# A decoder step on one core: the second prompt attention turned by diagonal products, with the diagonals on GpSimd

**Profiler page.** The page is one execution under the profiler, slowest core; times in us unless marked ns, Lnnn a source line. Parts: engine busy times, 40 slices in busy tenths (PEclk is TensorE's granted clock), DMA queues, the critical chain, the costliest instruction groups (busy, mean ns, idle before and its releaser), DMA issues.

```text
span 2033.4 us, 23246 instructions
## 1 busy us (share of the span) xinstructions
PE 1813.6 (89%) x8906; PEld 1521.7 (75%) x8906; DVE 611.9 (30%) x1458; ACT 228.0 (11%) x687; POOL 278.0 (14%) x346
## 2 busy tenths in 40 slices
PE   5999999799998969999999979899997644799997
PEld 4888777688998858888888868777775422588885
DVE  3111111354111024555444424244444420222002
ACT  0010101242110000000000000232222210000000
POOL 0000000222101003332333310000003324000000
PEclk8899999698555587999999989755558766899998
DMA  4699999400323286898888859800005557466441
GB/s 161 229 394 391 398 393 392 172 1 8 125 94 125 93 285 212 331 331 330 331 332 331 328 179 340 324 0 1 1 1 167 173 166 240 166 248 207 144 146 40
DMA packets 180926, 423.43 MB, mean 208 GB/s; under 512 B 13208, under 2 KB 154824, under 8 KB 178008
## 3 DMA queue, kind: packets, MB, share of 16 engines
q1 hardware_dynamic: 147992, 327.49, 43.5%
q0 software_dynamic: 25712, 84.25, 13.0%
q10 hardware_dynamic: 7120, 10.32, 1.6%
HBM read 413.88 MB, written 192.48 MB: 298 GB/s over the span
## 4 chain that ended last, share of the span: by engine, by line
PE 79%; DMA 6%; DVE 6%; issue 4%; POOLq 2%; ACTq 1%; ACT 1%; POOL 1%; SPq 0%; DVEq 0%
PE bank L574 21%; PE bank L731 6%; PE bank L744 6%; PE bank L815 6%; PE bank L617 5%; PE bank L709 4%; PE bank L662 4%; PE bank L688 4%; DMA wring<-a_w_in 3%; PE bank L762 3%; PE bank L765 3%; PE bank L769 3%; PE bank L888 2%; PE bank L875 2%; DMA a_win_sample<-oT 2%
## 5 line engine op out<-in xcount | busy, mean ns | idle before, releaser
L574 PE MATMUL bank<-hT,wring 128*128 128x264 f32 (+1 forms) x2000 | 468.2, 390 | 12.7 <-DVE hT L1065 7.9
L574 PEld LDWEIGHTS bank<-hT,wring 128*128 128x128 f32 (+1 forms) x2000 | 378.6, 192 | 80.7 <-DVE hT L1065 8.3
L512 POOL DMA_INDIRECT cring<-cache_b_kv,keyrow x128 | 126.7, 990 | 246.4 <-PE bank L769 216.1
L375 POOL DMA_DIRECT2D cring<-cache_b_kv x128 | 70.0, 547 | 490.3 <-issue 490.3
L617 PE MATMUL bank<-ident,turned 128*128 128x128 f32 (+1 forms) x544 | 114.3, 367 | 19.1 <-ACT turned L1582 18.6
L662 PE MATMUL bank<-ident,cring 128*128 128x128 f32 x512 | 104.5, 358 | 29.1 <-DVE bias L343 14.7
L617 PEld LDWEIGHTS bank<-ident,turned 128*128 128x128 f32 (+1 forms) x544 | 85.6, 238 | 54.5 <-issue 38.5
L731 PE MATMUL bank<-hT,wring 128*128 128x264 f32 x512 | 116.2, 391 | 8.2 <-DVE hT L1065 8.2
L815 PE MATMUL bank<-area,wring 128*128 128x264 f32 x512 | 119.2, 386 | 0.2 <-issue 0.2
L731 PEld LDWEIGHTS bank<-hT,wring 128*128 128x128 f32 x512 | 98.6, 193 | 25.8 <-issue 8.6
L662 PEld LDWEIGHTS bank<-ident,cring 128*128 128x128 f32 x512 | 84.4, 199 | 44.1 <-issue 22.3
(11 more groups left out here) (271 smaller groups left out, 2054.7 us busy)
## 6 DMA issues: line engine op xcount, KB each, us to landing
a_win_sample<-cache_a_win SPq DMA_DIRECT2D x64, 2047.0 KB, 17.5
wring<-a_w_in SPq DMA_DIRECT2D x36, 1024.0 KB, 17.9
wring<-mlp_w_up SPq DMA_DIRECT2D x32, 1024.0 KB, 5.3
wring<-mlp_w_down SPq DMA_DIRECT2D x32, 1024.0 KB, 5.1
a_win_sample<-cache_a_win SPq DMA_DIRECT2D x16, 2044.0 KB, 12.6
cring<-cache_a_win POOLq DMA_DIRECT2D x48, 512.0 KB, 5.7
cring<-cache_b_kv POOLq DMA_DIRECT2D x128, 128.0 KB, 3.2
cring<-cache_b_kv SPq DMA_DIRECT2D x128, 128.0 KB, 3.1
```

Source lines behind the costliest of these rows:

```text
L375: eng.dma_start(cring[:, i % NC, j * GW:(j + 1) * GW], src).then_inc(landed_sem[i % NC], 16)
L512: pool.indirect_dma_start(out=land[:, s4, u * 512:(u + 1) * 512], out_offset=None, in_=rows, in_offset=bass.IndirectOffsetOnAxis(ap=keyrow ...
L574: mm = pe.matmul(bk[half][0:width, 0:R], wring[:, blk % NW, c, half * P:half * P + width], rhs[:, c, :], start=(c == 0), stop=(c == DC - 1))
```

**Timings so far.**

| | us |
|---|---|
| three runs | 2026.72, 2031.74, 2030.8 |
| median | 2030.8 |
| profiled execution | 2035.07 |
| its span | 2033.4 |
| TensorE busy | 1813.6 (89%) |
| VectorE, ScalarE, GpSimd busy | 611.9, 228.0, 278.0 |
| mean granted clock of TensorE | 0.83 of full speed |

**Task.**

```python
logit_c = einsum('bqgrd,bngd->bqgrn', qg, kc) * ATTN_SCALE + bias_c
p_c = masked_softmax(logit_c, dist_c >= 0)
o_c = einsum('bqgrn,bngd->bqgrd', p_c, vc)
...
o_s = ...   # selected blocks: with 256 prompt tokens, all of them
o_w = ...   # window of 512: all causal tokens
gate = sigmoid(...)  # (query, head, 3)
o = gate[..., 0:1] * o_c + gate[..., 1:2] * o_s + gate[..., 2:3] * o_w
```

**Change tried.** It rewrites the second prompt attention and what stands before it.

- The blocks of b_w_in come in the order 4 to 10, then 0 to 3: keys and values, gates, then the queries. The gates' turn, the hidden layer, the samples' gates and the second product of the compressed rows stand between query tiles.
- The bias is stored divided by the scale (one more GpSimd operation over 128x4096, and another form of the 15-key bias). VectorE then makes -(score + bias) * scale and its minimum with one instruction a branch (tensor_tensor_reduce, which is issued with a read of its accumulator), and ScalarE takes exp(-x + minimum).
- The factors are made before the turn. GpSimd writes the three diagonals of a unit, identity times factor, with one TENSOR_TENSOR over 128x384. The turn multiplies by these, so turned probabilities come already weighted.
- The value product has values stationary (64 columns) and turned probabilities moving (128 columns); the three branches add up in one PSUM group, which gives the output as features. VectorE copies it to its place, and there is no turn_out.
- Scores are made two units ahead (three buffers for the logits, where there were two). The turned probabilities and the diagonals lie where the projection's input was.
- GpSimd's loads of the samples' second half wait in its list behind the 32 diagonals. The samples' query with its zeros (qz) is made after the attention.

```diff
+B_ORDER = (4, 5, 6, 7, 8, 9, 10, 0, 1, 2, 3)
...
+            nc.gpsimd.tensor_scalar(bias[:, :, :], bias[:, :, :], 1 / SCALE, None, ALU.mult).then_inc(S["mix_ready"], 1)
...
-            for i in range(2 * NB, len(items)):
+            load(2 * NB)
+            load(2 * NB + 1)
+            for u in range(2 * H):
+                pool.wait_ge(S["bfactor_ready"], u + 1)
+                if u >= 2:
+                    pool.wait_ge(S["probs_turned"], 2 * H + u - 1)
+                nc.gpsimd.tensor_tensor(DG[:, u % 2], ident[:, :].unsqueeze(1).broadcast_to([P, 3, P]),
+                                        rc2[:, 3 * (u % 4):3 * (u % 4) + 3].unsqueeze(2).broadcast_to([P, 3, P]), ALU.mult).then_inc(S["bdiag_ready"], 1)
+            for i in range(2 * NB + 2, len(items)):
                 load(i)
...
+                if i == 14:
+                    pe.wait_ge(S["gate_ready"], 1)
...
+                if i == 15:
+                    for k in range(2):
+                        for j in range(16):
+                            mm = pe.matmul(bk[4 + k][:, 0:60], w1[:, k, j // 8, j % 8, :], XTp[:, k, j % 8 // 2, j % 2, :, j // 8:j // 8 + CMP],
+                                           start=(j == 0), stop=(j == 15))
...
+            def turn_b(u):
+
+                n = u % 2 + 1
+                if u >= 2:
+                    pe.wait_ge(S["pt_ready"], U0 + u - 1)
+                pe.wait_ge(S["bdiag_ready"], u + 1)
+                L, dg = LB[:, u % 3, :], DG[:, u % 2]
+                b = bk[3] if n == 1 else bk[4]
+                pe.matmul(b[0:CMP, 0:P], L[:, 0:CMP], dg[:, 0, :], start=True, stop=True)
+                for j in range(2 * n):
+                    out = bk[5][:, 0:P] if j == 3 else b[:, (1 + j) * P:(2 + j) * P]
+                    mm = pe.matmul(out, L[:, 16 + j * P:16 + (j + 1) * P], dg[:, 1 + j // n, :], start=True, stop=True)
+                mm.then_inc(S["probs_turned"], 1)
...
-                o, pt = bk[6 + u % 2], PB[:, u % 2, :]
-                pe.matmul(o[:, 0:HD], pt[0:CMP, 0:P], vcP[0:CMP, g * HD:(g + 1) * HD], start=True, stop=True)
+                o, pt = bk[6 + u % 2][q0:q0 + HD, 0:P], PB[:, u % 2, :]
+                pe.matmul(o, vcP[0:CMP, g * HD:(g + 1) * HD], pt[0:CMP, 0:P], start=True, stop=False)
                 for k in range(2):
                     for j in range(n):
-                        mm = pe.matmul(o[:, (k + 1) * HD:(k + 2) * HD], pt[:, (1 + k * n + j) * P:(2 + k * n + j) * P],
-                                       kvrow[:, j, (3 + 2 * k) * GW + g * HD:(3 + 2 * k) * GW + (g + 1) * HD],
-                                       start=(j == 0), stop=(j == n - 1))
+                        mm = pe.matmul(o, kvrow[:, j, (3 + 2 * k) * GW + g * HD:(3 + 2 * k) * GW + (g + 1) * HD],
+                                       pt[:, (1 + k * n + j) * P:(2 + k * n + j) * P], start=False, stop=(k == 1 and j == n - 1))
...
             score_b(0)
+            score_b(1)
             for u in range(2 * H):
-                if u + 1 < 2 * H:
-                    score_b(u + 1)
-                n = 2 * (u % 2 + 1)
-                turn_probs((U0 + u, u), [CMP + 1] + [P] * n, LB[:, u % 2, :])
+                if u + 2 < 2 * H:
+                    score_b(u + 2)
+                turn_b(u)
                 if u:
                     pv_b(u - 1)
             pv_b(2 * H - 1)
+            pe.wait_ge(S["pt_ready"], 4 * H)
             pe.wait_ge(S["o_evac"], 4 * H)
-            turn_out(DC)
...
+                dve.tensor_tensor_reduce(L[:, 0:CMP], (bk[0] if qt == 0 else bk[2])[:, 0:CMP], bias_c[:, qt, h, :], -SCALE, 1e29,
+                                         ALU.add, ALU.min, mn[:, 0:1])
...
+            for u in range(2 * H):
+                if u + 1 < 2 * H:
+                    logits_b(u + 1)
+                weigh_b(u)
+                if u >= 2:
+                    out_b(u - 2)
...
+            exp_b(0)
             for u in range(2 * H):
...
+                if u + 1 < 2 * H:
+                    exp_b(u + 1)
+                pt_b(u)
```

More of the change, by code:

```diff
@@ L641, in _, with turn_out @@
             pv_a(2 * H - 1)
-            def turn_out(first):
+            def turn_out():
                 for c in range(DC):
-                    if c >= 2 or first:
-                        pe.wait_ge(S["ot_evac"], first + c - 1)
+                    if c >= 2:
+                        pe.wait_ge(S["ot_evac"], c - 1)
                     for rt in range(RT):
@@ L827, in _ @@
             held = None
[L828 to L854, removed]
-            mm.then_inc(S["hidp_done"], 1)
-            pe.wait_ge(S["hidp_ready"], 2)
@@ L1349, in _ @@
-            ins.then_inc(S["gate_diag"], 1)
-            dve.wait_ge(S["gateb_done"], 1)
-            dve.tensor_copy(gS.rearrange("p t k -> p (t k)"), bk[3][:, 0:6]).then_inc(S["gates_ready"], 1)
+                if i == 14:
+                    dve.wait_ge(S["gate_ready"], 1)
+                    dve.wait_ge(S["rows_turned"], 60)
+                    for st in range(NS):
+                        ins = dve.tensor_tensor(g48[:, st], cb[0:48, CB_48:CB_48 + 32].unsqueeze(1).broadcast_to([48, NJ, 32]),
+                                                gT[0:48, SEQ + NJ * st:SEQ + NJ * (st + 1)].unsqueeze(2).broadcast_to([48, NJ, 32]), ALU.mult)
+                    ins.then_inc(S["gate_diag"], 1)
@@ new lines, in _ @@
+                if i == 15:
+                    dve.wait_ge(S["gate_turned"], 1)
+                    dve.tensor_copy(grow.rearrange("p t h k -> p t (h k)"), bk[2][:, 0:96].rearrange("p (t n) -> p t n", t=RT)).then_inc(S["gates_ready"], 1)
+                if i == 18:
+                    dve.wait_ge(S["gateb_done"], 1)
+                    dve.tensor_copy(gS.rearrange("p t k -> p (t k)"), bk[3][:, 0:6]).then_inc(S["gates_ready"], 1)
+                    dve.wait_ge(S["kcp_done"], 1)
+                    for y in range(2):
+                        dve.tensor_copy(kcP[64 * y:64 * y + 64], bk[6][0:HD, 0:60])
+                    dve.tensor_copy(vcP[0:CMP, :], bk[7][0:CMP, 0:GW]).then_inc(S["kcp_ready"], 1)
@@ new lines, in _, with logits_b @@
+            U0 = 2 * H
+            def logits_b(u):
+                h, qt = u // 2, u % 2
+                n = (qt + 1) * P
+                dve.wait_ge(S["scores_done"], U0 + u + 1)
+                if u >= 3:
+                    dve.wait_ge(S["probs_turned"], U0 + u - 2)
+                L, mn = LB[:, u % 3, :], mx2[:, 3 * (u % 4):3 * (u % 4) + 3]
+                b, o = (bk[0], 16) if qt == 0 else (bk[1], 0)
+                dve.tensor_tensor_reduce(L[:, 0:CMP], (bk[0] if qt == 0 else bk[2])[:, 0:CMP], bias_c[:, qt, h, :], -SCALE, 1e29,
+                                         ALU.add, ALU.min, mn[:, 0:1])
+                for k in range(2):
+                    ins = dve.tensor_tensor_reduce(L[:, 16 + k * n:16 + (k + 1) * n], b[:, o + k * n:o + (k + 1) * n], bias[:, h, 256 - n:256],
+                                                   -SCALE, 1e29, ALU.add, ALU.min, mn[:, 1 + k:2 + k])
+                ins.then_inc(S["logits_read"], 1)
```

178 lines of the change are left out of this document (89 added, 89 removed).

**After the run.** The edit saved 4.1% of the run time.

| | before | changed |
|---|---|---|
| runs, us | 2026.72, 2031.74, 2030.8 | 1929.27, 1954.71, 1959.5 |
| median | 2030.8 | 1954.7 |
| profiled execution, its span | 2035.07, 2033.4 | 1929.27, 1927.6 |
| mean granted clock there | 0.83 | 0.88 |
| mean granted clock in the other runs | | 0.865, 0.866 |

The changed kernel is faster: ratio 0.9592, 95% interval 0.9469 to 0.9714. The interval leaves out executions over 1.5% above the kernel's fastest (here 1959.5, and it counts a fourth one of 1956.69); the medians in this text leave none out, since with this kernel such times turn out to be its own and not a disturbance. The forecast was 1920; the median missed it by 35, and the runs lie 30 us apart, where those of before lie 5 apart.

The account below looks back on a forecast made before the run. The prediction took TensorE at half clock in the second prompt attention as the bound. Gains 12 - 2 + 91.5 + 5 + 4.5 = 111 from 2035.1 gave 1924, as median 1920; range 1905 to 2018.

Parts of the forecast that it names:

- Full clock nearly throughout: Main case for the second prompt attention: TensorE at granted clock 1.00, 1905 to 1945 us, chance 0.62.
- the case that got 0.09: Mixed case in the second prompt attention: the clock comes back on the way, or falls and rises; 1945 to 2003 us.
- its term for the start: Start of the second prompt attention: TensorE idles some 2.4 us before the first turn, within 5 us added to the pairs.
- The rival: Second prompt attention: the clock stays at half after idle time at its start; gain 19, 2012 us, chance 0.24.
- Part 1: Stretch ahead of the second prompt attention: projecting keys and values first gains 12 us, less 2 for possible half clock.
- Part 2: Second prompt attention at full clock: 16 pairs of 6.4 us plus 5 make 107.5 against 198.95, gain 91.5.
- The chain of 5.5: Softmax work beside TensorE in the second attention: 5.5 us a pair, just inside TensorE's 6.4.
- on GpSimd at every other unit: Sign in the second attention: TensorE's waits, where any, would be on GpSimd's diagonal at every other unit.
- The diagonal: GpSimd's writing of a unit's diagonals: 1.0 us, bounds 0.8 and 2.0; at 2.0 GpSimd leads, 1936 us.
- The value product's 0.4 a pair: Second attention at half clock: streaming 128 columns of probabilities past 64 of values gains 0.4 us a pair.
- Part 3: Behind the second attention: no turning of the output gains 5 us, full clock up to the selected rows' first transposes 4.5.
- The rule against the change: Diagonals: the skill puts two-input elementwise work on VectorE, GpSimd about twice as slow; prediction's ratio 1.3, sum unaffected.

Follow-up runs that it names:

- e6: Kernel before with only the new order of b_w_in and the zero-padded query's wait moved behind the attention; median 2015.7 us, ratio 0.9933.
- e4: Changed kernel with the value products' operands exchanged back (64 columns of values stream) and the output left unturned; median 2014.1 us.
- e9: Kernel before with the new order of b_w_in and the new value product layout, without diagonals, old softmax steps; median 1969.5 us.
- e7: Changed kernel with the last query tile moved behind the first two units' scores, and each unit's diagonals written three times by GpSimd; median 1991.8 us.
- e12: Changed kernel with the last query tile behind the first two units' scores, each unit's diagonals written by three GpSimd instructions; median 1925.0 us.
- e5: Changed kernel with the value products' operands exchanged back, output unturned, and the last query tile behind the first two units' scores; median 1935.2 us.
- e1: Changed kernel run again with no edit; median 1963.3 us, six runs from 1943.1 to 1987.1.
- e3: Changed kernel with eight matmuls whose product nobody reads put before the first turn; median 1928.3 us.

**Why the prediction was right and where it was wrong.**

**Bound and mechanism: right.** The stage was bound by TensorE at half clock; nearly all of the gain is the clock's. e6 and e4 show that the new order alone (a gain of 11 us), or all but the layout (2014), leaves it at half but for a few us, e9 that order and layout together bring it back for most of the stage.

**Case: wrong.** "Full clock nearly throughout", with 0.62, happened in neither profile of the changed kernel. What happened is the case that got 0.09: it falls and comes back. The step of the forecast that failed is its term for the start: the idle time before the first turn (2.4 us, 1.78 measured) stands in the 5 us of the sum as time alone, and the half clock behind it at nothing. The clock was at half for 20.5 us in one profile and for 133 in the other. The rival named that fall, but its "Once down, the old stage never got it back in 200 us" let it last to the end, as if there were only those two ways. The rows that now stream through the value products were named there as a reason for the clock to stay. They don't keep it from falling at the start; in every profile of the new layout the clock, once back, was held until a wait of over 1 us (e7, e12) or the stage's end, where the old one held it for 3.4 us in e4 and for 65 in e5.

That 1954.7 lies in the range says little, as 1905 to 2018 holds nearly everything between the two cases; it lies in neither case's own band, but in "mixed", 1945 to 2003. And the profiled execution, 1929, in the main case's band, is luck: it is the fastest of all ten of the changed kernel, and the clock had fallen in it too. How soon the clock returns differs between executions of one kernel, and the forecast had no term for that.

**Terms**, against the profiled execution:

- Part 1, 12 less 2: measured 12.2. The hidden layer ran at full clock (7.25 us), so the 2 were not lost.
- Part 2, a pair of 6.4: measured 6.83. With the records as priced (5.8) the six hand-overs are 1.0, not 0.6. 16 x 0.43 = 7 us. The half clock at the start, about 19 us of it with TensorE at work, costs 19 x (1 - 6.83 / 12.41) = 8.5, which no term held. Together they are more than the 12.5 by which 119.97 exceeds 107.5; the start was shorter than the 5 allowed.
- The chain of 5.5: with three diagonals, 2.64 in place of 0.82, it leads at 7.50, which gives 7.50 - 2.64 + 0.82 = 5.7 with one; e12, with 1.76 at 7.07, gives 6.1. So it is longer than summed, and its margin under 6.83 is 0.7 to 1.1. TensorE's waits "on GpSimd at every other unit" were none from 1320 to 1400.
- The diagonal, 1.0 with bounds 0.8 and 2.0: 0.827, at the lower end. The price of the upper bound, 16 us (1936), doesn't follow from the prediction's own sum: the chain at 2.0 is 6.5, 0.1 above 6.4, so 1.6 us. In the same way a diagonal would have to take 8.8 us, not 8, to make a pair of 13.3, and 10 us would give about 2050, not 2060.
- The value product's 0.4 a pair at half clock: nothing. 12.41 before, in e1 and in e4. The rival at half clock should have been 6 later, 2018; e6 and e4 fell near it.
- Part 3, 5 and 4.5: 5.5 and 3.6. GpSimd's scaling took 10.56 instead of 8.9 at most, still hidden, 15.63 us of idle time being left behind it.
- 5.5 us came from work ahead of b_w_in that the change doesn't touch; 3.7 of it was there at 493 us, where the first attention's clock had come back earlier (0.78 against 0.50 in the window 372 to 388).
- The rule against the change: VectorE's 0.558 against GpSimd's 0.827 is a ratio of 1.48, above my 1.3. The Trainium skill's GPSIMD Engine Reference, section 4.1, says about 2; the direction agrees, the size doesn't, and the time doesn't feel it, as foreseen.

Open: what in the layout keeps the clock. The runs show that it is not TensorE's busy time and not the length of the work, as both are equal in the two layouts. Nor is it the 64 columns alone: the first prompt attention has them too, and had 1.00 from 390 to 478 us. Why, what sets how long the clock stays down, and why e5's executions spread as they do, the runs don't tell.

**What to carry to other kernels.**

Where TensorE's clock is at half in a long stage, ask three things apart: what makes it fall (here the waits of 0.5 and 1.8 us and the short products at the stage's start, of which the 1.8 alone isn't the cause), whether it comes back and how soon, and whether this stream of matmuls holds it then; a change that answers only the last gives a faster kernel with a wide spread. Put real work into the gap at the start of a stage (the last tile of the stage ahead, behind the first scores): 36 us for 2.3 us of waits. And give the softmax chain a margin: waits that are worth 7 us by themselves came with 65 more in e7.

**What was not expected of the hardware.**

- TensorE fell from 1.00 to 0.50 in e5 with no wait at all, in e3 2.8 us after its only wait, of 0.52, and stayed at 0.50 for 132 us in e1 while busy 131.63. The Trainium skill, TensorE: Matmul & The Clock Gate, Part 1, ties the clock to how busy the engine has been, which neither e5 nor e1 bears out here; before, too, 180.00 us of 180.00 were busy at 0.50. The same part of the Trainium skill also says that the slow start of one and the same kernel differs from run to run, at under 1% of a span. The stretch here lies in a kernel's midst; the traces agree that its length differs (20.5 and 133 us), but e1's 132 us cost 132 x 0.45 = 59 us, 3%.
- Exchanging the operands of a product (128 columns past 64, or 64 past 128) left the pair's time the same at both clocks: 12.41 and 12.41, 6.83 and 6.86.
- Waits of 1.04 to 1.06 us had a fall of the clock behind them in e7 and in e12. In e9 one of 1.01 and one of 1.33 us (up to 1416.07 and 1421.18) had none for 7 us and more, with TensorE busy only 8.10 of 12.00 us; so the length of a wait doesn't decide it alone:
```profile
1416.00:1428.00 12.00, 8.10 (x54) 5.10 (x54) 8.07 (x32) 2.24 (x8) 0.00 (x0) 1.00 0.01 3
```
- Of 28 executions of the kernel before that ran beside the experiments one took 1979.5 us, the others 2021.4 to 2042.7. Its mean granted clock was 0.863, the others' 0.828 to 0.838; it left no trace, so that the old layout once got the clock back in this stage is likely, but not shown.
- GpSimd took 0.602 us for 128x128 by a per-row scalar and 0.827 for 128x384 by a broadcast tensor; three small instructions cost more than twice the one.
